# Gated heads: block levels of the scores as one product for each 128-token block instead of one for each 64-token chunk

**Profiler page.** How to read it: one execution, slowest core, us unless ns; L and a number is a source line. 1 busy time by engine, 2 the same in 40 slices (tenths; PEclk the granted TensorE clock), 3 DMA queues, 4 the chain that set the end, 5 groups by cost and what they waited for, 6 DMA issues and landing times.

```text
span 2120.4 us, 33486 instructions
## 1 busy us (share of the span) xinstructions
PE 2095.9 (99%) x12577; PEld 1807.0 (85%) x12577; DVE 1504.6 (71%) x2282; ACT 1005.1 (47%) x1667; POOL 766.5 (36%) x474
## 2 busy tenths in 40 slices
PE   8999999999999999999999999999999999999997
PEld 6888888888888999997878999998888878999996
DVE  3306555643369877768977889985787877898985
ACT  3415555643344444445464444444666655344433
POOL 2322333344440343334754233333333234233332
PEclk9999999999999999999999999999999999999999
DMA  8211222166542223232123232332222123233231
GB/s 313 77 64 60 80 71 77 51 208 212 184 151 98 90 104 106 90 120 86 59 87 113 70 116 94 101 109 90 80 81 79 49 66 120 74 99 111 90 117 53
DMA packets 59986, 217.31 MB, mean 102 GB/s; under 512 B 6672, under 2 KB 7824, under 8 KB 58704
## 3 DMA queue, kind: packets, MB, share of 16 engines
q1 hardware_dynamic: 59856, 215.54, 30.7%
HBM read 213.42 MB, written 2.10 MB: 102 GB/s over the span
## 4 chain that ended last, share of the span: by engine, by line
PE 87%; DVE 6%; ACT 3%; issue 3%; DMA 1%; DVEq 0%; POOL 0%; ACTq 0%; SPq 0%
PE ps L713 12%; PE ps L715 12%; PE ps L714 12%; PE ps L1162 8%; PE ps L1161 8%; PE ps L1160 8%; PE ps L1175 5%; PE ps L1176 5%; PE ps L1177 5%; PE ps L943 1%; PE ps L944 1%; PE ps L942 1%; PE ps L1037 1%; PE ps L1047 1%; DMA x_res<-in_x 1%
## 5 line engine op out<-in xcount | busy, mean ns | idle before, releaser
L513 POOL TENSOR_TENSOR w_lo<-w_raw,w_hi 128x1024 fp32r<-128x1024 f32 (+1 forms) x183 | 440.5, 2428 | 669.2 <-ACT w_hi L1543 662.2
L713 PE MATMUL ps<-h_hi,w_lo 128*128 128x512 f32 x1008 | 407.8, 405 | 2.4 <-DVE h_lo L2178 0.8
L715 PE MATMUL ps<-h_hi,w_hi 128*128 128x512 f32 x1008 | 393.3, 390 | 0.0
L714 PE MATMUL ps<-h_lo,w_hi 128*128 128x512 f32 x1008 | 393.1, 390 | 0.0
L1543 ACT ACTIVATE w_hi<-w_raw 128x1024 fp32r<-128x1024 f32 (+1 forms) x190 | 192.4, 1037 | 155.3 <-PE ps L715 85.8
L713 PEld LDWEIGHTS ps<-h_hi,w_lo 128*128 128x128 f32 x1008 | 189.3, 188 | 50.7 <-issue 8.7
L1160 PE MATMUL ps<-ht_hi,w_lo 128*128 128x256 f32 x816 | 231.0, 283 | 0.2 <-DVE x L2452 0.2
L1161 PE MATMUL ps<-ht_lo,w_hi 128*128 128x256 f32 x816 | 230.9, 283 | 0.0
L1162 PE MATMUL ps<-ht_hi,w_hi 128*128 128x256 f32 x816 | 230.9, 283 | 0.0
L715 PEld LDWEIGHTS ps<-h_hi,w_hi 128*128 128x128 f32 x1008 | 189.3, 188 | 40.4
L714 PEld LDWEIGHTS ps<-h_lo,w_hi 128*128 128x128 f32 x1008 | 189.5, 188 | 38.2 <-issue 1.0
(11 more groups left out here) (475 smaller groups left out, 4620.4 us busy)
## 6 DMA issues: line engine op xcount, KB each, us to landing
w_raw<-in_w_ffn_in SPq DMA_DIRECT2D x132, 512.0 KB, 3.7
out_raw<-in_w_ffn_out SPq DMA_DIRECT2D x57, 512.0 KB, 6.1
w_raw<-in_w_hg SPq DMA_DIRECT2D x40, 512.0 KB, 3.7
w_raw<-in_w_conv_gate SPq DMA_DIRECT2D x32, 512.0 KB, 3.7
w_raw<-in_w_merge SPq DMA_DIRECT2D x32, 512.0 KB, 4.5
ada_w<-in_w_ada SPq DMA_DIRECT2D x32, 512.0 KB, 4.7
w_raw<-in_w_cp SPq DMA_DIRECT2D x20, 512.0 KB, 3.6
w_raw<-in_w_qkv SPq DMA_DIRECT2D x16, 512.0 KB, 3.6
```

What stands on the lines that cost most here:

```text
L513: pool.tensor_tensor(w_lo[s][:, 0:n], raw[s][:, 0:n], w_hi[s][:, 0:n].bitcast(F32), ALU.subtract).then_inc(lo_done[s], 1)
L713: pe.matmul(out, wl, hi, start=first, stop=False)
L714: pe.matmul(out, wh, lo, start=False, stop=False)
L715: return pe.matmul(out, wh, hi, start=False, stop=last)
```

**Starting point.**

| | us |
|---|---|
| time, median of 3 (lowest, highest) | 2124.44 (2122.84, 2125.49) |
| profiled execution, span | 2120.4 |
| TensorE products busy | 2095.9 (99%) |
| TensorE weight loads busy | 1807.0 (85%) |
| VectorE busy | 1504.6 (71%) |
| ScalarE busy | 1005.1 (47%) |
| granted TensorE clock, mean over the span | 0.996 |

**Computes.**

```python
def hgrn2_mixer(h, w_in, lb, gn_g, w_out):
    z = h @ w_in
    q, f_raw, i, g = jnp.split(z, 4, axis=-1)
    f = lb + (1.0 - lb) * jax.nn.sigmoid(f_raw)
    log_f, k = jnp.log(f), 1.0 - f
    ...
    def step(S, inp):                       # one chunk of 64 tokens
        qt, kt, vt, bt = inp                # bt: cumulative sum of log_f
        diff = bt[:, :, :, None, :] - bt[:, :, None, :, :]
        decay = jnp.exp(jnp.where(tril[:, :, None], diff, -jnp.inf))
        scores = jnp.einsum('bhtk,bhsk,bhtsk->bhts', qt, kt, decay)
        o = scores @ vt + (qt * jnp.exp(bt)) @ S
        ...
    o = rmsnorm_per_head(o) * gn_g * jax.nn.silu(g)
    return o @ w_out
```

**Change tried.** For the six block levels the loop over eight 64-token chunks becomes one over four 128-token blocks. Each product now loads 128 columns of `hx` as weights in place of 64 and writes all 128 partitions of PSUM in place of one half, and it streams the second halves of 128 tokens (64 columns) in place of those of 64 (32 columns). The products between two different chunks of a block are new; the mask leaves them out. The diagonal level (l = 0), the masks, VectorE's work and the semaphore counts are as before.

```diff
-                for n in range(NCH):
-                    cols, rows = slice(n * CH, (n + 1) * CH), slice(n % 2 * CH, n % 2 * CH + CH)
+                for n in range(NCH if l == 0 else TT):
                     if l == 0:
+                        cols, rows = slice(n * CH, (n + 1) * CH), slice(n % 2 * CH, n % 2 * CH + CH)
                         mm = pe.matmul(ps[rows, bank, cols], hk[par][:, cols], hq[par][:, cols], start=True, stop=True)
                     else:
-                        mm = pe.matmul(later(ps[rows, bank, cols], l), hx[l - 1][:, cols],
+                        cols = slice(n * P, (n + 1) * P)
+                        mm = pe.matmul(later(ps[:, bank, cols], l), hx[l - 1][:, cols],
                                        later(hx[l - 1][:, cols], l), start=True, stop=True)
                 mm.then_inc(S["hg_scores_mm"], 1)
```

**Outcome.** The edit cost 0.64% of the run time.

The changed kernel takes 2136.01 us (median; 2135.89 to 2137.84) against 2123.64 us for the kernel before on the same chip: 12.4 us more, ratio 1.0064 with a 95% interval of 1.0052 to 1.0077. The profiled execution has a span of 2134.2 us, 13.8 us more than before.

What follows compares the result with a forecast made beforehand. TensorE was taken to set the pace over the gated heads, with VectorE and ScalarE's loop about as long. 18 us added over eight heads less about 3 us absorbed gave 15 us: 2139.5 us, range 2130 to 2146.

Steps and rivals of the forecast that it cites:

- The mechanism: Block levels on TensorE: full-width products cannot share the array, so each load and product must follow the one before.
- two terms: Gated heads on TensorE: 18 us of added block-level work over eight heads, and about 3 us absorbed by idle time.
- That neighbours overlap because they use opposite halves: Block levels before: neighbouring 64-column products write different halves of the partitions, so at 30 ns they must overlap.
- That the load and not the stream sets the pace: Block levels after: full-width float32 load sets 100 to 122 ns; rival, 64 streamed columns at 0.06 us, within 0.2% 10%.
- the two places from which the forecast priced them: 128x128 loads with 128 streamed columns, 122 ns each; starts of line 764 with one streamed column, 100 ns apart.
- The size of a head: Block levels of one head: 48 x 0.107 = 5.1 us in place of 2.9, so 2.3 us more.
- What idle time absorbs: Gated heads: TensorE's 4.3 us of idle time absorbs about 3 us of the added work.
- That VectorE's lateness hides behind TensorE: Gated heads: levels reach VectorE more slowly, but it lags TensorE some 2 us, so most hides behind TensorE's lengthening.
- That a saving on TensorE would buy little, while an addition shows: Gated heads: VectorE and ScalarE's loop is about as long; a TensorE addition beyond 4.3 us of idle time shows.

**Why the prediction was right.**

The forecast was 15 us slower, 2139.5 us with a range of 2130 to 2146; the kernel became 12.4 us slower, 2136.01 us. The mechanism was right; two terms were sized too small, with opposite effects on the sum.

**Main cause.** Each 128-column load takes both halves, and such loads follow each other 115 ns apart on average (5.50 us for the 48 records of a head). The 64-column loads of before went to two halves of the array that work side by side, 30 ns a record (2.88 us for 96). Halving the count and nearly quadrupling the spacing adds 2.62 us a head, more than TensorE's idle time can take up. This was shown directly: with the products of before unchanged but all written to the same half of the partitions, the levels took 5.66 us a head and the kernel 2137.51 us, 0.72% (0.55% to 0.89%) over before.

**That neighbours overlap because they use opposite halves:** right, though neighbours need not alternate. The spacing is 59 ns in one half and 30 ns in two, with either 32 or 64 streamed columns. The runs choose the half by the PSUM partitions that a product writes; that these stand for halves of the array is the reading, and no run separates the two.

**That the load and not the stream sets the pace:** right. With 64-column loads in both halves and the doubled stream, unwanted scores included, the levels took 2.91 us and the kernel 2122.07 us, no different from before. With 128-column loads and half the stream they still took 5.54 us where the clock was full. Single starts of 128-column float32 loads lie 112 ns apart in steady runs with 32 and 64 streamed columns, and also in the two places from which the forecast priced them, with 1 streamed column and with 128. The Trainium skill, "TensorE: Matmul & The Clock Gate", section "LDWEIGHTS (loading the stationary operand)", gives a load's time as its columns divided by 1.2, in ns, whatever the rows: by it 107 ns for 128 columns and 53 for 64. As a spacing between starts the trace comes within 5 ns of it, with 112 and 58; a load's own record is longer, 192 and 138 ns in the median. The Trainium skill, "TensorEngine Tiling (Array Packing)", section "Key Properties", says that different tiles of the array can run loads and products in parallel. The trace of before agrees, with starts in pairs 6 ns apart.

**The size of a head:** a little low. The spacing was set at 107 ns, between 100 ns read from products with one streamed column and 122 ns from products with 128; it is 115. Both readings were blurred at their ends: the 100 ns contain a first step of 28 ns, and the 122 ns contain the change to the next line. Between, both lie at 112, so the number of streamed columns, 1 or 128, makes no difference to the spacing of these loads. The rest is the first step of a head, 160 ns. That makes 2.62 us a head instead of 2.3. Seven heads at 2.62 and the last, whose levels stand among output products (about 2.1 us more, from the starts in the two traces without an idle time of 0.62 us before), make 20.5 us instead of 18.

**What idle time absorbs:** 3 us were allowed, and the traces show more. TensorE lost 4.2 us of idle time between 1500 and 1740 us (4.33 before, 0.10 after). Another 1.6 us of the profiled executions is clock. Before, TensorE sat idle for 1.77 us near the end of the loop, waiting to begin the output products, and right after it the granted clock went to half; these two windows (columns: length, busy us and records of the engines, clock, DMA share, GB/s) are of before:

```profile
1695.00:1701.50 6.50, 4.85 (x130) 4.45 (x128) 5.23 (x18) 5.23 (x6) 4.99 (x3) 1.00 0.70 220
1702.00:1705.50 3.50, 3.50 (x10) 2.76 (x9) 3.29 (x8) 0.00 (x0) 0.00 (x0) 0.52 0.27 109
```

From 1702.16 to 1705.56 us eight products took 3.40 us that take 8 x 0.227 = 1.82 us at the full clock. After, this idle time is gone and the clock reads 1.00 in all windows of the heads. So 20.5 - 4.2 - 1.6 = 14.7 us, against 13.8 us between the spans; the last 0.9 us is not assigned. The clock term does not belong to every execution. With 64-column loads and the doubled stream TensorE had the same wait, 1.76 us, and the clock stayed full in the same window, in a profiled execution of 2118.8 us, 1.6 us less than before:

```profile
1702.00:1705.50 3.50, 3.50 (x17) 2.89 (x16) 3.31 (x7) 0.00 (x0) 0.00 (x0) 1.00 0.27 102
```

The added work and the absorbed time were both sized too small. These two errors pull in opposite directions, which is luck, and the added time came out 2.6 us too high (15 against 12.4 us).

**That VectorE's lateness hides behind TensorE:** right. After the change TensorE is busy for 211.00 of 211.00 us over the heads and no opening waits for VectorE. The lag of some 2 us that the forecast named was not measured by itself.

**That a saving on TensorE would buy little, while an addition shows:** right. With a quarter of the block-level products, about 17 us of TensorE's work left out, the kernel took 2121.31 us, no different from before, and the loop kept its 30.50 us a head. After the change TensorE's own work sets the loop, 32.71 us.

**What to carry to other kernels.**

For small float32 products on TensorE, count the weight columns and the halves of the array that they leave free before counting instructions: 96 loads of 64 columns in opposite halves (2.9 us) beat 48 loads of 128 columns (5.5 us), though both load 6144 columns. Streamed columns were free here as long as the load set the pace: with narrow loads in both halves 64 in place of 32 changed 2.88 us to 2.91. To read a pace from a trace, look at single starts in the middle of a run; a group's length divided by its count carries the steps at its ends, as the 100 and 122 ns for what is 112 show.

An engine that sits just behind the critical loop gave no gain when its work was cut (2.2 us less a head left the period at 30.50 us), and added work cost almost in full beyond its slack (2.6 us more a head made it 32.71).

**What the runs showed of the hardware that was not expected.**

Putting four products of one half in a row did not serialise them: 35 ns a record, where a run in one half alone takes 59. So TensorE overlapped the two halves although four products of one half stood between in program order.

The granted clock can be part of the price. The changed kernel with half its stream kept the same 5.5 us a head where the clock was full, but the clock fell to half (1.2 GHz) in or just after the levels of every head, with TensorE busy throughout, and it took 2168.21 us, 32 us more than the changed kernel while computing less. Where the clock was at half, the starts of its levels lay 213 ns apart instead of 112. With 64-column loads all in one half and 32 streamed columns the clock stayed at 1.00 over the heads. What makes the difference stays open.
